# Key projections over 40 columns of each grid row, picked by a TensorE register

## What was changed

A key tile is computed for 40 of each grid row's 48 columns, 320 tokens in place of 384. Which 40, depends on the core: the first column (0 or 8 of the 48) comes with the inputs, is loaded into SBUF and read into a register of TensorE, and both the moving side and the PSUM output of every key matmul take their place from it. The other 8 columns of the key bank are cleared once, by a memset at the start. The high and low parts of the features become 32 tensors in place of one. What reads the key bank afterwards still takes 384 columns. `at` is renamed `view`.

```diff
+REACH = 40
...
+    first_key = dram("first_key", [1, 1], dt=I32)
...
+        first_in = sb("first_in", [1, 1], I32)
...
-            h_hl = sb("h_hl", [P, KT, 2, S], F32R, first)
+            h_hl = [[sb(f"h_{part}{k}", [P, S], F32R, first) for part in ("hi", "lo")] for k in range(KT)]
...
             sp.dma_start(vec[:, :], vecs).then_inc(s["vec_in"], 16)
+            sp.dma_start(first_in[:, :], first_key).then_inc(s["first_in"], 16)
...
             nc.vector.memset(zeros[:, :], 0.0).then_inc(s["ones_set"], 1)
+            nc.vector.memset(ps[:, K_BANK, 0:KEYS], 0.0).then_inc(s["keys_zero"], 1)
...
-                    MM(out_ps, hi(u, c), tok(h_hl[:, kk, 0, :]), start=kk == 0, stop=False)
-                    MM(out_ps, hi(u, c), tok(h_hl[:, kk, 1, :]), start=False, stop=False)
-                    mm = MM(out_ps, lo(u, c), tok(h_hl[:, kk, 0, :]), start=False, stop=kk == KT - 1)
+                    MM(out_ps, hi(u, c), tok(h_hl[kk][0][:, :]), start=kk == 0, stop=False)
+                    MM(out_ps, hi(u, c), tok(h_hl[kk][1][:, :]), start=False, stop=False)
+                    mm = MM(out_ps, lo(u, c), tok(h_hl[kk][0][:, :]), start=False, stop=kk == KT - 1)
...
-                    head_tile(u, half, ps[:, K_BANK, 0:KEYS], lambda v: v.rearrange("p (b c) -> p b c", b=ROWS)[:, :, GRID_W - KEY_W:])
+                    head_tile(u, half, ps[:, K_BANK, 0:KEYS].rearrange("p (b c) -> p b c", c=KEY_W)[:, :, bass.ds(first, REACH)],
+                              lambda v: v.rearrange("p (b c) -> p b c", b=ROWS)[:, :, bass.ds(first + (GRID_W - KEY_W), REACH)])
...
+            pe.wait_ge(s["first_in"], 16)
+            first = nc.values_load(first_in[0:1, 0:1], engines=[nc.tensor.engine], min_val=0, max_val=KEY_W - REACH, skip_runtime_bounds_check_because="kernel() stores 0 or KEY_W - REACH")
+            pe.wait_ge(s["keys_zero"], 1)
             for u in range(N_UNITS):
...
+            "first_key": np.full((1, 1), block % 2 * (KEY_W - REACH), np.int32),
```

More of the change, by code:

```diff
@@ L36 @@
 F32R = mybir.dt.float32r
+I32 = mybir.dt.int32
 CORES = 8
@@ L229, in build_program, with dram @@
     nc = bass.Bass("TRN2", target_bir_lowering=False)
-    def dram(name, shape, kind="ExternalInput"):
-        return nc.dram_tensor(name, shape, F32, kind=kind).ap()
+    def dram(name, shape, kind="ExternalInput", dt=F32):
+        return nc.dram_tensor(name, shape, dt, kind=kind).ap()
     weights = dram("weights", [N_UNITS - 2 * NX, P, GW])
@@ L349, in build_program @@
         ps = ctx.enter_context(nc.psum_tensor("ps", [P, 8, 512], F32))
-        names = """vec_in const_in ones_set x_sq_done sq_pairs sq_added sq_summed rstd_log rstd_ready h_hi h_lo h_own_ready tok_turned tok_ready
+        names = """vec_in first_in keys_zero const_in ones_set x_sq_done sq_pairs sq_added sq_summed rstd_log rstd_ready h_hi h_lo h_own_ready tok_turned tok_ready
             lb_step qk_scale hi_done lo_done unit_done
@@ L407, in tile_of, with view @@
             return v[:, (t + 1) % 4 * n:((t + 1) % 4 + 1) * n]
-        def at(v, start, *dims):
+        def view(v, start, *dims):
             v = v[:, :]
@@ L414, in cum_own @@
         def cum_own():
-            return at(cum_w, 0, [CW, 2], [GRID_W, 2], [1, SEG])
+            return view(cum_w, 0, [CW, 2], [GRID_W, 2], [1, SEG])
         def dir_col(v, h, d):
@@ L616, in _ @@
                 act.wait_ge(x_ready[[k0 <= k < k1 for k0, k1 in X_PIECES].index(True)], 16)
-                A(h_hl[:, k, 0, :], x_in[:, k, :], ACT.Copy, scale=norm_col(k)).then_inc(s["h_hi"], 1)
+                A(h_hl[k][0][:, :], x_in[:, k, :], ACT.Copy, scale=norm_col(k)).then_inc(s["h_hi"], 1)
                 for u in range(STARTED):
@@ L705, in h_low @@
                 dve.wait_ge(s["h_hi"], k + 1)
-                STT(h_hl[:, k, 1, :], x_in[:, k, :], norm_col(k), h_hl[:, k, 0, :].bitcast(F32), ALU.mult, ALU.subtract).then_inc(s["h_lo"], 1)
+                STT(h_hl[k][1][:, :], x_in[:, k, :], norm_col(k), h_hl[k][0][:, :].bitcast(F32), ALU.mult, ALU.subtract).then_inc(s["h_lo"], 1)
             def add_squares(j):
@@ L734, in norms @@
                     nc.vector.tensor_copy(rstd_col[:, t * P:(t + 1) * P].rearrange("p (b c) -> p b c", c=TILE_W), by_block(rstd[OWN:P, :])[:, :, (t + 1) % 4])
-                nc.vector.tensor_copy(at(prob, 0, [SEG, 4], [1, SEG]), at(rstd[OWN:P, :], FAR - P, [GRID_W, 4], [1, SEG])).then_inc(s["rstd_by_col"], 1)
+                nc.vector.tensor_copy(view(prob, 0, [SEG, 4], [1, SEG]), view(rstd[OWN:P, :], FAR - P, [GRID_W, 4], [1, SEG])).then_inc(s["rstd_by_col"], 1)
             def scale_z(h, d):
@@ L784, in distances @@
                     TT(o, v, ref.to_broadcast([P, 2, n, 2 * half]), ALU.subtract)
-                TT(lev_k[:, :, NLEV, :], at(cum_w, 0, [CW + SEG, 2], [1, OWN]), at(cum_w, SEG, [CW - 1 + SEG, 2], [0, OWN]), ALU.subtract).then_inc(s["dist_ready"], 1)
+                TT(lev_k[:, :, NLEV, :], view(cum_w, 0, [CW + SEG, 2], [1, OWN]), view(cum_w, SEG, [CW - 1 + SEG, 2], [0, OWN]), ALU.subtract).then_inc(s["dist_ready"], 1)
             def own_keys(h):
@@ L791, in own_keys @@
                     dve.wait_ge(s["inner_done"], h)
-                TT(own_k[:, :, :].rearrange("p d (a t) -> p d a t", a=2), at(neg, FAR, [OT0 + NEAR, 2], [GRID_W, 2], [1, SEG]),
-                   at(OML, h, [H, 2], [0, 2], [0, SEG]), ALU.mult)
-                last = TT(gap_k[:, :, :], at(neg, FAR + SEG, [OT0 + NEAR, 2], [1, SEG]), at(OML, h, [H, 2], [0, SEG]), ALU.mult)
+                TT(own_k[:, :, :].rearrange("p d (a t) -> p d a t", a=2), view(neg, FAR, [OT0 + NEAR, 2], [GRID_W, 2], [1, SEG]),
+                   view(OML, h, [H, 2], [0, 2], [0, SEG]), ALU.mult)
+                last = TT(gap_k[:, :, :], view(neg, FAR + SEG, [OT0 + NEAR, 2], [1, SEG]), view(OML, h, [H, 2], [0, SEG]), ALU.mult)
                 last.then_inc(s["ownk_ready"], 1)
@@ L809, in level_sides @@
                 TT(lev_k[:, :, 0:NLEV, :], lev_k[:, :, 0:NLEV, :], k, ALU.mult)
-                between = at(lev_k.rearrange("p d l t -> p (d l t)"), NLEV * OWN + SEG, [NSUM * OWN - SEG, 2], [1, SEG])
+                between = view(lev_k.rearrange("p d l t -> p (d l t)"), NLEV * OWN + SEG, [NSUM * OWN - SEG, 2], [1, SEG])
                 TT(between, between, gap_k[:, :, :], ALU.mult).then_inc(s["levk_ready"], 1)
@@ L870, in place_soft @@
                 nc.vector.tensor_copy(att_n[:, h * OWN:(h + 1) * OWN], turned_p[:, OWN:2 * OWN])
-                nc.vector.tensor_copy(at(att_n, H * OWN + h * QW, [H * QW, 2], [QW // 2, 2], [1, QW // 2]),
-                                      at(turned_p, 0, [2 * OWN + QW // 2, 2], [SEG, 2], [1, QW // 2])).then_inc(s["p_placed"], 1)
+                nc.vector.tensor_copy(view(att_n, H * OWN + h * QW, [H * QW, 2], [QW // 2, 2], [1, QW // 2]),
+                                      view(turned_p, 0, [2 * OWN + QW // 2, 2], [SEG, 2], [1, QW // 2])).then_inc(s["p_placed"], 1)
             def squares_of_heads(name):
```

## The computation

```python
h = _rms(x, norm_g[i])                                   # 512 tokens x 2048 features
u = h @ w_in[i]
(hq, hi, hf_fwd, hf_bwd, hgate, nq, nk, nv, ngate, m_a, m_b) = jnp.split(u, _SPLITS, axis=-1)
oa = _hgrn2_bidir(hq, hi, hf_fwd, hf_bwd, lower[i, 0], lower[i, 1])     # 8 heads of 128
...
q = _rms(nq.reshape(B, S, 8, 128), na_qnorm[i])
k = _rms(nk.reshape(B, S, 8, 128), na_knorm[i])
# a query sees all 8 rows and, of each row, a window of 16 columns
c_start = jnp.clip(c - 16 // 2, 0, 64 - 16)
col_in = (c[None, :] >= c_start[:, None]) & (c[None, :] < c_start[:, None] + 16)
s = jnp.where(col_in, q . k * (hd ** -0.5) + bias, NEG)
ob = softmax(s) @ v
...
x = x + (sigmoid(m_a) * ya + sigmoid(m_b) * yb) @ w_out[i]
```

## Where the time went without the edit

| | before |
|---|---|
| median of 3 runs | 632.28 us (631.71 to 633.71) |
| the profiled execution, its own time | 632.48 us |
| its span, slowest core (all cores) | 630.9 us (626.8 to 630.9) |
| TensorE matmuls, busy | 579.6 us, 92%, 3512 matmuls |
| TensorE weight loads, busy | 373.6 us, 59% |
| VectorE, ScalarE busy | 230.4 us (37%), 220.8 us (35%) |
| DMA moved | 175.25 MB, mean 278 GB/s |
| granted TensorE clock, mean of the 8 cores' span | 0.988 to 0.991 |

### Profiler output for the unedited kernel

How to read it: one execution, slowest core, us unless ns; L and a number is a source line. 1 busy time by engine, 2 the same in 40 slices (tenths; PEclk the granted TensorE clock), 3 DMA queues, 4 the chain that set the end, 5 groups by cost and what they waited for, 6 DMA issues and landing times.

```text
span 630.9 us, 9847 instructions; the slowest of 8 cores (626.8 to 630.9 us)
## 1 busy us (share of the span) xinstructions
PE 579.6 (92%) x3512; PEld 373.6 (59%) x3512; DVE 230.4 (37%) x443; ACT 220.8 (35%) x300; POOL 10.8 (2%) x23
## 2 busy tenths in 40 slices
PE   2999999999999999999999968989999999977665
PEld 1785466676576676666666747668878843311111
DVE  2974147546436346346255317521010101000001
ACT  3955206544355246256156044433222410000001
POOL 1000000000000000000000000010000000000000
PEclk9999999999999999999999997999999999999999
DMA  7997999977796796896995871999997999999995
GB/s 231 334 306 245 337 340 329 331 235 237 218 310 210 237 312 201 260 298 202 272 300 185 265 255 41 272 343 328 340 308 225 295 339 340 316 348 335 316 339 175
DMA packets 49598, 175.25 MB, mean 278 GB/s; under 512 B 5712, under 2 KB 5856, under 8 KB 49552
## 3 DMA queue, kind: packets, MB, share of 16 engines
q1 hardware_dynamic: 48160, 170.44, 83.2%
q0 software_dynamic: 1392, 4.20, 2.1%
HBM read 173.04 MB, written 1.57 MB: 277 GB/s over the span
## 4 chain that ended last, share of the span: by engine, by line
PE 78%; DMA 8%; SPq 7%; DVE 2%; issue 2%; ACT 2%; DVEq 0%; ACTq 0%
PE ps L1078 24%; PE ps L1087 12%; PE ps L1088 10%; PE ps L1089 10%; SPq L445 7%; PE ps L1122 4%; PE ps L1112 4%; PE ps L1114 4%; PE ps L1113 3%; DMA spare<-weights 3%; DMA w_raw<-weights 3%; DMA x_in<-x_feat 2%; PE ps L1185 1%; PE ps L1164 1%; PE ps L1172 1%
## 5 line engine op out<-in xcount | busy, mean ns | idle before, releaser
L1087 PE MATMUL ps<-h_hl,w_hl 128*128 128x512 f32 (+2 forms) x384 | 139.3, 363 | 22.4 <-DVE w_hl L701 19.5
L1088 PE MATMUL ps<-h_hl,w_hl 128*128 128x512 f32 (+2 forms) x384 | 132.7, 346 | 0.0
L1089 PE MATMUL ps<-h_hl,w_hl 128*128 128x512 f32 (+2 forms) x384 | 132.6, 345 | 0.0
L1078 PE MATMUL ps<-w_raw,h_own 128*64 128x512 f32 x512 | 123.2, 602 | 0.0
L1087 PEld LDWEIGHTS ps<-h_hl,w_hl 128*128 128x128 f32 x384 | 74.1, 193 | 59.0 <-issue 54.1
L701 DVE TENSOR_TENSOR w_hl<-w_raw,w_hl 128x1024 fp32r<-128x1024 f32 x54 | 65.9, 1221 | 78.2 <-ACT w_hl L505 78.0
L505 ACT ACTIVATE w_hl<-w_raw 128x1024 fp32r<-128x1024 f32 x54 | 56.1, 1052 | 76.3 <-DMA w_raw<-weights 75.3
L1088 PEld LDWEIGHTS ps<-h_hl,w_hl 128*128 128x128 f32 x384 | 74.3, 194 | 5.7 <-issue 1.0
L1089 PEld LDWEIGHTS ps<-h_hl,w_hl 128*128 128x128 f32 x384 | 74.2, 193 | 5.7
L1078 PEld LDWEIGHTS ps<-w_raw,h_own 128*64 128x64 f32 x512 | 35.6, 136 | 49.4 <-issue 44.6
L594 ACT ACTIVATE mix_t<-ps,vec 128x512 f32<-128x512 f32 x32 | 22.0, 687 | 64.9 <-PE ps L1114 64.9
(11 more groups left out here) (202 smaller groups left out, 634.0 us busy)
## 6 DMA issues: line engine op xcount, KB each, us to landing
w_raw<-weights SPq DMA_DIRECT2D x229, 512.0 KB, 7.1
spare<-weights SPq DMA_DIRECT2D x79, 512.0 KB, 17.5
x_in<-x_feat SPq DMA_DIRECT2D x7, 512.0 KB, 15.2
w_raw<-x_col SPq DMA_DIRECT2D x6, 512.0 KB, 8.2
merge_dram<-g_tmp POOLq DMA_DIRECT2D x4, 256.0 KB, 7.1
spare<-x_col SPq DMA_DIRECT2D x2, 512.0 KB, 17.3
merge<-merge_dram POOLq DMA_DIRECT2D x1, 1024.0 KB, 12.6
both<-bias POOLq DMA_DIRECT2D x8, 96.0 KB, 5.4
```

Source lines behind the costliest of these rows:

```text
L1078: mm = MM(ps[c * OWN:(c + 1) * OWN, BANKS[g], :], side, raw(u)[:, halves(c)], start=first, stop=last)
L1087: MM(out_ps, hi(u, c), tok(h_hl[:, kk, 0, :]), start=kk == 0, stop=False)
L1088: MM(out_ps, hi(u, c), tok(h_hl[:, kk, 1, :]), start=False, stop=False)
L1089: mm = MM(out_ps, lo(u, c), tok(h_hl[:, kk, 0, :]), start=False, stop=kk == KT - 1)
```

## Forecast, written ahead of the run

The prediction took TensorE to bound the stage of the change. From 632.3 us it subtracted 8.7 us for 312 key matmuls and added 0.5 us for register addresses, giving 624 us, range 620.5 to 634.

## Measured

New time over old: 0.9881, so faster.

| | before | after |
|---|---|---|
| median of 6 runs each | 632.19 us (631.71 to 633.71) | 624.82 us (624.29 to 625.85) |
| ratio, 95% interval | | 0.9881 (0.9868 to 0.9895) |
| span of the profiled execution, slowest core (all cores) | 630.9 us (626.8 to 630.9) | 623.0 us (620.8 to 623.0) |
| TensorE matmuls, busy | 579.6 us | 566.9 us |
| instructions in all | 9847 | 9889 |

In some executions of a kernel the cores of one die or of both show a lower granted clock and the time is 2% longer or more; the times and ratios here are of the executions without that.

A forecast was written before the change was run, and what follows sets the result against it.

The forecast's parts named there:

- What bounds the stage: Stage of the change, 200 to 300 us: TensorE busy all 100 us, DMA share 0.76, VectorE 50 us; TensorE bounds it.
- The size of the saving: Each key matmul, 64 tokens fewer: about 0.031 us by pitch, taken as 0.028 because short strided rows stay.
- the 312 matmuls counted: Key matmuls expected to gain: 384 less 48 and 24 in tiles that gain nothing, worth 8.7 us.
- What uses the time saved: Stage of the change: time a key tile saves on TensorE can be used by the tiles behind it.
- The parts counted as lost: Key tiles expected to gain nothing: 48 matmuls in the opening and 24 late in the stage, out of 384.
- The opening: Head 0's two key tiles, 48 matmuls: TensorE waits there for weights to arrive and be split, so no gain.
- The tile in front of the long chain at the end of the stage: 24 matmuls gain nothing: VectorE and ScalarE work, 369.8 to 387.3 us, sets the last tile's start at 388.6.
- Registers: Key matmul addresses held in a register: a small cost of 0.5 us, nearly nothing if prepared once and reused.
- a price of one extra instruction per matmul and address: Key matmuls: two more 0.059 us instructions, pitch 0.236 us, about 654 us; chance of slower by over 0.3%: 0.21.

## Looking back

### Why the prediction was right, and which of its terms were not

Forecast: 624 us, between 620.5 and 634. Measured: 624.82 us, 7.4 us or 1.2% faster than before. **The cause is the number of tokens that each key matmul streams.** With every part of the change kept but all 384 tokens per matmul, the kernel took 632.19 us, ratio to before 1.0 (0.9989 to 1.0012); with the 320 tokens but the first column fixed in the program instead of held in a register it took 625.14 us. The total was right, the sum was not: its terms were off in both directions.

- **What bounds the stage.** The forecast read from a busy share of 100 us in 100 that TensorE bounds the stage, and priced a matmul by the distance from start to start and not by its length. Right as to the price: in the middle of the stage a key matmul went from 0.180 to 0.147 us on four cores and to 0.150 on the other four, and on the slowest core the last key tile started 7.8 us earlier. That TensorE alone bounds the stage held before the change and no longer after it.
- **The size of the saving, too small.** The forecast took 0.028 us a matmul, the measured steps are 0.033 and 0.030, in the mean 0.0315. It marked down the 0.031 that a line between tiles of 256 and 384 tokens gives, for short strided rows; those cost little (256 tokens in rows of 32 take 0.120 us, 0.118 in one piece). On the 312 matmuls counted this is 9.8 us in place of 8.7. The Trainium skill, "TensorE: Matmul & The Clock Gate", section "Wait — 56ns, not 53.3ns?", gives a start-to-start distance of N / 2.4 GHz plus about 2.5 ns for back-to-back matmuls. An estimate by it makes 64 tokens worth 26.7 ns. The step from 256 to 320 strided tokens measures that (0.120 to 0.147), the step from 320 to 384 on the same cores does not (0.147 to 0.180), and each of the three lies 11 to 18 ns above the formula.
- **What uses the time saved, missed.** This is the step that failed: "what a key tile saves there, the tiles behind it can use". In each of heads 2 to 6 a chain of VectorE and ScalarE work, from the last gate tile to the decays of the next small matmuls, takes 20.3 us. TensorE's own work up to the key sums, just in front of those small matmuls, was 20.9 us before, so the chain had 0.6 us of slack and no wait showed it. Two key tiles less 0.8 us each bring that work to 19.3 us, and TensorE now waits: from the key sums to the matmuls behind the small ones it takes 2.26 us in place of 1.72, 0.54 more in a head. With one ScalarE operation of 0.95 us taken out of the chain, the period of a head fell from 45.4 to 44.85 us and the kernel took 622.97 us, 1.9 less; the same edit in the kernel before gave 632.45 us, nothing. With eight columns fewer again (256 tokens) the period stayed at 45.4 us and the kernel took 622.6 to 623.3 us, where TensorE as the only bound would give about 616. So about 0.55 us a head, 2.7 us in all, is given back; on the four cores with 0.150 us a matmul, where less was saved, about 0.45 and 2.2.
- **The parts counted as lost.** The opening, which waits for weights, holds the two key tiles of head 0, and the forecast gave it no gain. The start of head 0's small matmuls varies between cores by about 2 us, but its mean over the eight cores is steady: 84.1, 84.2 and 84.3 us in the three kernels with 384 tokens, 83.3 to 83.6 in the four with 320, 82.3 with 256. So about 0.8 us, the saving of one of the two tiles, was kept. The tile in front of the long chain at the end of the stage: that chain lasts 17.5 us in both kernels, and TensorE's wait behind the tile grows from 0.31 to 1.26 us, so it gained nothing, as forecast.
- **Registers.** The forecast allowed 0.5 us and held a price of one extra instruction per matmul and address (654 us) for possible. The profile counts 42 instructions more in all. Of these 37 are TensorE's register arithmetic, and all 37 stand in head 0's two key tiles: each address is worked out once, and the later tiles reuse it. On the same columns the pitch is 0.147 us with the register and without it, and 0.180 in both at 384 tokens. No price can be measured.
- **The sum by what was measured**: 9.8 us in the 312 matmuls and 0.8 in the opening, less 2.2 to 2.7 us of wait, is 7.9 to 8.4 us. In the mean of the eight cores the small matmuls behind the last key tile start 7.9 us earlier (391.8 us before, 383.9 after). The time of the kernel shows 7.4; the rest is within its interval. That the forecast fell within 1 us of the time was partly luck: 1.1 us too little for the matmuls, 0.8 us in the opening and 0.5 us for registers nearly cancel the 2.2 to 2.7 us of new wait that it did not see.

### What to carry to other kernels

An engine at 100% busy says what bounds a stage now, not by how much. Before counting a saving in full, take the chain on the other engines that feeds the next wait, from its start to the time its result is ready, and compare it with what the busy engine has to do meanwhile: only about the difference can be saved there (here 0.6 us and what the key sums could fill, 1.0 us a head of the 1.6). Once a chain binds, cutting TensorE further gives nothing there, and cutting the chain, worth nothing before, starts to pay.

### What the runs showed of the hardware

TensorE takes the addresses of the moving side and of the PSUM output from a register at no cost that can be measured, with the address values computed once, in the first two key tiles: on the same columns 0.180 us a matmul at 384 tokens and 0.147 at 320 in either form.

At the same number of tokens, read in eight strided rows, the distance between matmuls depends on which columns are taken. At 384 tokens it is 0.180 us for columns 16 to 63 and 0.175 for 8 to 55; at 320 it is 0.147 us for columns 24 to 63 and 0.150 for 16 to 55; at 256 tokens it is 0.120 on all eight cores. So the step from 320 to 384 tokens is 0.025 to 0.033 us, by the columns. The place of the output in its PSUM bank moved together with the columns, and which of the two does it was not tried.

The Trainium skill, "TensorE: Matmul & The Clock Gate", section "Back-to-back issue gap", gives about 131 ns per matmul at N = 512 for a stream of weight loads and matmuls; here, at a granted clock of 1.00 and with a weight load for each, the chain of waits of the changed kernel steps by 0.23 us:

```profile
339.45 0.23 PE ps L1094
339.68 0.23 PE ps L1095
```

The measurement decides: at 512 tokens the matmuls of this kernel follow each other at 0.23 us, not at 0.131.
